# A shared last phase for prompt and sample, the diagonals of the norm emitted earlier, the first loads in another order, and the output tile around the products of v

**Trace summary.** One profiled execution on the slowest core, in us unless ns is written; L12 is line 12 of the kernel. 1 busy time (PEld: TensorE's weight loads), 2 busy tenths in 40 slices (PEclk: granted clock), 3 DMA queues, 4 the chain that ended last, 5 costly groups with the idle time before them and its releaser, 6 DMA issues.

```text
span 1525.9 us, 25485 instructions; the slowest of 8 cores (1506.9 to 1525.9 us)
## 1 busy us (share of the span) xinstructions
PE 1283.2 (84%) x7432; PEld 680.8 (45%) x7432; DVE 849.1 (56%) x2028; ACT 587.8 (39%) x1041; POOL 266.5 (17%) x446
## 2 busy tenths in 40 slices
PE   0325889888789989998999899989998897978877
PEld 0112445444435545554455445544554444444443
DVE  1433757564564656665665567556755666345454
ACT  1223333344623335433543354335433455232331
POOL 0000212221211112111221121112111202011120
PEclk9967999998999999999999999999999987779999
DMA  9692444864725445455654455545444513543655
GB/s 286 223 322 95 168 151 161 268 195 155 223 91 180 139 152 166 152 146 159 173 147 151 151 168 152 152 146 173 139 152 145 178 37 89 122 137 83 132 118 134
DMA packets 68969, 240.78 MB, mean 158 GB/s; under 512 B 7807, under 2 KB 9343, under 8 KB 63589
## 3 DMA queue, kind: packets, MB, share of 16 engines
q1 hardware_dynamic: 68261, 237.06, 50.9%
q0 software_dynamic: 576, 2.10, 0.9%
HBM read 202.54 MB, written 38.69 MB: 158 GB/s over the span
## 4 chain that ended last, share of the span: by engine, by line
PE 70%; DVE 12%; DMA 6%; issue 5%; ACT 4%; SPq 2%; POOL 1%; DVEq 0%; ACTq 0%; POOLq 0%
PE ps_f L660 40%; PE ps_f L735 15%; PE ps_f L656 6%; DMA sb_xb<-x 3%; PE ps_st L692 2%; DVE sb_W L1044 2%; DMA sb_wout<-wblk 2%; PE ps_o L708 1%; DVE sb_Call L1115 1%; PE ps_f L629 1%; PE ps_f L638 1%; DVE sb_E L1042 1%; PE ps_t L723 1%; DVE sb_stt L1126 1%; PE ps_o L704 1%
## 5 line engine op out<-in xcount | busy, mean ns | idle before, releaser
L660 PE MATMUL ps_f<-sb_hT,sb_ring 128*128 128x512 bf16 (+1 forms) x3456 | 773.9, 377 | 46.7 <-ACT sb_th L833 21.3
L660 PEld LDWEIGHTS ps_f<-sb_hT,sb_ring 128*128 128x128 bf16 x3456 | 330.7, 102 | 409.8 <-issue 136.7
L735 PE MATMUL ps_f<-sb_wout,sb_ycat 128*128 128x512 bf16 x1024 | 234.1, 383 | 0.6 <-ACT sb_gm L837 0.5
L1212 POOL TENSOR_TENSOR sb_stt<-sb_stt,sb_mhalf 128x1 f32<-128x1 f32 x132 | 91.2, 691 | 654.8 <-DVE sb_stt L1131 646.2
L735 PEld LDWEIGHTS ps_f<-sb_wout,sb_ycat 128*128 128x128 bf16 x1024 | 99.3, 99 | 119.5 <-issue 15.5
L656 PE MATMUL ps_f<-sb_ring,sb_hT 128*128 128x256 bf16 x1056 | 127.6, 276 | 2.1 <-ACT sb_kT L821 2.1
L856 ACT ACTIVATE sb_hn<-ps_o,sb_stt 128x256 bf16<-128x256 f32 x132 | 74.1, 561 | 139.8 <-POOL sb_stt L1214 124.4
L850 ACT ACTIVATE sb_Cbf<-sb_Call,sb_dLbc 128x514 bf16<-128x514 f32 x120 | 86.0, 717 | 94.9 <-DVE sb_Call L1115 80.6
L1206 POOL TENSOR_TENSOR sb_ycat<-sb_pooled,sb_szp 128x1024 bf16<-128x1024 bf16 x32 | 68.9, 2154 | 277.2 <-DVE sb_halo L1059 122.2
L1164 DVE TENSOR_TENSOR sb_tmp<-ps_f,sb_gate_bc 128x512 f32<-128x512 f32 x64 | 44.2, 690 | 125.1 <-PE ps_t L723 67.3
L656 PEld LDWEIGHTS ps_f<-sb_ring,sb_hT 128*128 128x128 bf16 x1056 | 103.8, 99 | 21.4 <-issue 3.4
(11 more groups left out here) (139 smaller groups left out, 1462.4 us busy)
## 6 DMA issues: line engine op xcount, KB each, us to landing
sb_ring<-scr SPq DMA_DIRECT2D x168, 512.0 KB, 4.9
sb_wout<-wblk SPq DMA_DIRECT2D x41, 1024.0 KB, 12.6
sb_xb<-x SPq DMA_DIRECT2D x66, 512.0 KB, 5.5
y<-sb_xb SPq DMA_DIRECT2D x33, 512.0 KB, 5.6
scr<-sb_ring SPq DMA_DIRECT2D x28, 512.0 KB, 9.4
sb_xreg<-xT SPq DMA_DIRECT2D x56, 256.0 KB, 3.7
sb_xreg<-st_Cn SPq DMA_DIRECT2D x4, 1028.0 KB, 6.5
Cn_o<-sb_xreg SPq DMA_DIRECT2D x4, 1028.0 KB, 11.5
```

What stands on the lines that cost most here:

```text
L660: i = pe.matmul(bk[:, 0:N], lhsT=w[:, kc * 256 + f * 128:kc * 256 + (f + 1) * 128], rhs=hv(h)[:, kc, 0:N], start=(kc == 0), stop=(kc == 7))
L735: i = pe.matmul(bk[:, 0:512], lhsT=yv(h)[:, ec, tt * 128:(tt + 1) * 128], rhs=wout[:, ec, nh * 512:(nh + 1) * 512], start=(ec == 0), stop= ...
L1212: g.tensor_tensor(out=q[:, 12:13], in0=q[:, 9:10], in1=mhalf[:], op=ALU.pow).then_inc(S["pool_done"], tick("pool_done", "hr", n))
```

**Old kernel.**

| | us |
|---|---|
| median of 3 runs | 1528.64 (1528.12 to 1601.17) |
| the profiled execution, its own time | 1527.62 |
| its span, slowest core (core 6) | 1525.9 |
| spans of the eight cores | 1506.9 to 1525.9 |
| TensorE busy | 1283.2 (84%) |
| VectorE, ScalarE, GpSimd busy | 849.1, 587.8, 266.5 |
| moved by DMA | 240.78 MB, mean 158 GB/s |

**Reference program.**

```
h   = rmsnorm(x, g_norm) * (1 + scale) + shift           # shift, scale, gate from c
u   = h @ w_in                                           # xp, zp, q, k, v, o, zm, ig, fg
y_pool = pool_mixer(xp) * silu(zp)                       # trailing means, windows 2/4/8/16
hm  = mlstm_sequence(q, k / 16, v, ig, log_sigmoid(fg))  # 4 heads of 256, state C, n, m
y_m = head_layernorm(hm) * g_head * sigmoid(o) * silu(zm)
x   = x + gate * (concat(y_pool, y_m) @ w_out)
y   = rmsnorm(x, g_final)                                # one layer, D = 1024
```

**Patch.** Six things change.

1. **Diagonals.** The four scalings of the identity leave the unit `rbc` and become a unit `dg`, one group of fillers earlier: group 5 instead of 6 for tiles 2 to 7, group 0 instead of together with `rbc` for tile 8 (whose `rbc` goes to group 1).
2. **First loads.** The four x loads of tile 0 go ahead of all staged weights. The fourth lands in `gate_bc`, as a fourth buffer. ScalarE squares them ahead of the first casts.
3. **Tile 1.** Its transposed x is loaded whole into the region of tile 0's (`xt1`, once tile 0's `ht` is done) instead of through three small buffers, and the x loads of tile 1 are issued right behind. Its norm moves behind the output gate's projection (o) of step 0, its diagonals, `rbc` and `ht` behind all projections of step 0.
4. **Output tile.** In phases from step 8 on the two halves of the output tile stand around the first product of v, where they stood around the products of q.
5. **Shared phase.** Steps 28 and 29, 30 and 31, and so on share one phase of five chunks: two prompt chunks, the sample chunk, two prompt chunks. Its fillers are one output tile and the projections of the next prompt step and the next sample step. The sample gets buffers of its own: q, k, gates in unused room of `hT[0]`, v and the row factors in new small tiles. The gate unit of tile 8 and the sample's first projection go to the end of phase 27.
6. **End.** Phase 34 holds output tiles (6,3), (7,0), (7,1) and (7,2), with (8,0) and (7,3) after its last chunk. The masks become bfloat16.

```diff
+        self.chunks = [(s, j) for s in range(28) for j in range(4)]
+        for s in range(28, 36, 2):
+            self.chunks += [(s, 0), (s, 1), (s + 1, 0), (s, 2), (s, 3)]
...
-            pr = a[:1] + pr[:2] + a[1:] + pr[2:4] + [ysq] + pr[4:7] + [fin] + pr[7:9] + [sty] + pr[9:]
+            pr = self.proj(s + 1 if s < 28 else s + 2)
+            seq = pr[:4] + a[:1] + pr[4:6] + a[1:] + pr[6:8] + [ysq] + pr[8:11] + [fin] + pr[11:13] + [sty] + pr[13:]
...
+        if s == 27:
+            seq += self.gate(8) + self.gate_rest(8, self.proj(29))
+        elif s >= 28:
+            seq += self.proj(s + 3)
...
+            o = [self.out(*ht) for ht in ((6, 3), (7, 0), (7, 1), (7, 2), (8, 0), (7, 3))]
...
+            between = [[("C", dict(n=n))]]
+            if self.steps[q][0] == 8:
+                between = [[("C", dict(n=n))] + [("sst", dict(s=q, n=n, j=1))], [("sst", dict(s=q, n=n, j=2))], [("sst", dict(s=q, n=n, j=3))]]
+            self.put(groups[2 * k], s, 2 * k, between)
...
-            if (s == s0 + 3 and g == 6) if h < 8 else (s == 27 and g == 0):
+            if (s == s0 + 3 and g == 5) if h < 8 else (s == 27 and g == 0):
+                out += [("dg", dict(h=h))]
+            if (s == s0 + 3 and g == 6) if h < 8 else (s == 27 and g == 1):
                 out += [("rbc", dict(h=h, u="a"))] + [("xst", dict(h=h, kc=kc)) for kc in range(3)]
...
+        if s >= 28 and g == 3:
+            out += [("CbfS", dict(s=s + 1))]
...
         add("begin")
+        for k in range(4):
+            self.units += self.nrm(0, k)
         for i in range(4):
             add("cast", i=i)
             add("ada", k=i)
-        for k in range(4):
-            self.units += self.nrm(0, k)
+        add("dg", h=0)
         add("rbc", h=0, u="a")
...
         for i in range(8, 11):
             add("cast", i=i)
+        add("xt1")
...
-        seq += [(0, self.nrm(1, i)) for i in range(4)]
-        seq += [(1, [("rbc", dict(h=1, u="a"))])] + [(0, [("xst", dict(h=1, kc=kc)) for kc in range(3)])]
-        seq += pr[6:10]
...
+        seq += pr[6:12] + [(0, self.nrm(1, i)) for i in range(4)] + pr[12:]
+        seq += [(0, [("dg", dict(h=1))]), (1, [("rbc", dict(h=1, u="a"))])]
+        seq += [(0, [("ht", dict(h=1, kc=kc))]) for kc in range(8)]
...
-                elif kind == "rbc":
+                elif kind == "dg":
                     h = a["h"]
...
                 if kind == "begin":
                     sp.dma_start(out=cT[:], in_=cT_d).then_inc(S["ld_c"], 16)
-                    for i in range(3):
+                    for b in range(4):
+                        xload(b)
+                    for i in range(4):
                         stage(i)
-                    for b in range(3):
-                        xload(b)
-                    stage(3)
...
+                elif kind == "xt1":
+                    sp.wait_ge(S["act_done"], at("act_done", "ht", 0, 7))
+                    for kc in range(8):
+                        sp.dma_start(out=xt0[:, kc * NT:(kc + 1) * NT], in_=xT_d[kc * 128:(kc + 1) * 128, NT:2 * NT]).then_inc(S["ld_xt1"], tick("ld_xt1", "all", by=16))
```

More of the change, by code:

```diff
@@ L189, in nrm, with end_chunk, fillers @@
         return [("nrm", dict(h=h, i=i, b=self.new_x("nrm", h, i)))]
-    def chunk_A(self, n):
-        self.add("A", n=n)
-    def phase(self, s):
+    def end_chunk(self, s):
+        return self.cid[(s, 3 if self.steps[s][0] < 8 else 0)]
+    def fillers(self, s):
         h, p = self.steps[s]
[L196 to L203, removed]
+        nxt = s + 1
+        seq, main = [], []
         if s == 1:
@@ L240, in phase @@
[L240 to L263, removed]
-            self.add("B", n=n)
[L265 to L268, removed]
-            self.add("sst", s=s, n=n, j=2)
-            self.put(groups[3], s, 3)
-            self.add("sst", s=s, n=n, j=3)
-            self.put(groups[4], s, 4)
-            self.add("stC", s=s)
-            self.put(groups[5], s, 5)
-            if nxt is not None:
-                self.add("A", n=n + 1)
-            self.put(groups[6], s, 6)
-            self.put(groups[7], s, 7)
@@ new lines, in fillers @@
+            pr = self.proj(nxt)
+            seq += pr[:1] + later[0:1] + pr[1:2] + later[1:2] + pr[2:4] + later[2:3] + pr[4:]
+        elif s >= 8:
+            a, ysq, fin, sty = self.out(h - 1, p)
+            pr = self.proj(s + 1 if s < 28 else s + 2)
+            seq = pr[:4] + a[:1] + pr[4:6] + a[1:] + pr[6:8] + [ysq] + pr[8:11] + [fin] + pr[11:13] + [sty] + pr[13:]
+        else:
+            seq = main + self.proj(nxt)
+        if s == 0 or (s < 28 and self.steps[nxt][1] == 0 and nxt >= 8):
+            g = self.steps[nxt][0]
+            seq = self.gate(g) + self.gate_rest(g, seq)
@@ L289, in split, with put @@
         return groups
-    def put(self, group, s, g, after_first=()):
-        pend = list(after_first)
+    def put(self, group, s, g, between):
         for kind, a in self.extra(s, g):
@@ L375, in lay_out @@
         add("A", n=0)
-        for s in range(len(self.steps)):
+        for s in list(range(29)) + [30, 32, 34]:
             self.phase(s)
@@ L891, in vector_program @@
             v.memset(onesf[:], 1.0)
-            for b in range(2):
+            for b in range(3):
                 v.memset(va[b][:, :, 256:257], 1.0)
```

226 lines of the change are left out of this document (124 added, 102 removed).

**Effect.** Faster: a run takes 4.5% less time than it did.

The kernel before takes 1528.38 us here (median of ten runs, 1513.43 to 1673.48), the changed one 1452.92 us (1449.97 to 1596.14). The ratio of the two is 0.9549, with a 95% interval of 0.9492 to 0.9605: faster. The forecast was 1446 us in a range of 1416 to 1474. In the profiled execution of the changed kernel (1472.3 us) cores 2 and 3 ran part of their work at a lower clock, so I read the trace on core 4, which is undisturbed in both kernels.

A forecast was written before the change was run, and what follows sets the result against it. TensorE's work was taken to bound the middle except for the diagonals' wait, loads the start, small stalls the end. Gains of 24, 48 and 10 us, 82 in all, off 1527.62 us led to 1446 us, range 1416 to 1474.

The forecast's parts named there:

- First loads: At the start: x loads in front and tile 1's reordering bring tile 1's gate unit forward; 24 us, bounds 14 and 30.
- The two halves: At the start: tile 0's `ht` beginning earlier, 13 us, and tile 1's loads and order, the rest of 24 us.
- Diagonals: Spreading matmul of tiles 2 to 8: TensorE's wait for VectorE's diagonals goes; 48 us, bounds 24 and 51.
- The three terms of the earlier trace rows: Middle tiles: 5.59 us of wait, 1.2 us of clock, 1.0 us of spreading matmul; 7.8 us a tile.
- The rival in which the wait moves: In the middle: T or a bank then waits for VectorE, half of 48 us returns, 1470 us; chance 0.10.
- T of the following chunk: After the diagonals: late next, waiting for the head ScalarE normalises; 2 us taken off, leaving 48.
- Output tile: Phases with the moved output tile: same work later, nothing waits; 0 us, bounds 4 better and 40 worse.
- the slack of the x load: Middle phases: 12 us of cover left before ScalarE's square needs x; if gone, 2 us a phase, chance 0.05.
- Shared phases: From phase 27 to the end: fewer small stalls in paired steps and the last phase; 10 us, bounds 0 and 20.
- The price of 2 us a pair: Shared phases: three state updates wait behind VectorE's pooling of xp; 2 us lost a pair.
- The low-clock stage: Core 6, 1226 to 1393 us, clock 0.80: if gone, 1431 us, chance 0.08; if doubled, 1461, chance 0.10.
- The "slower" case: Low clock covers the steady middle, tile 2 to 1226 us: 151 us more, 1597 us; chance 0.03.

The follow-up runs named there:

- f1: Changed kernel with the first blocks ahead of the x loads, the sums of squares behind the modulation's products, and three x buffers instead of four; 1473.80 us, ratio 0.9697.
- f2: Changed kernel with tile 1's sums of squares, diagonals and spreading matmul again ahead of the last eight products of step 0; 1466.64 us, ratio 0.9681.
- e7: Changed kernel with the first staged blocks again ahead of the first x loads and sums of squares behind the modulation's products; ratio 0.9571.
- e4: Changed kernel with the diagonals directly ahead of the spreading matmul again for tiles 2 to 8; 1498.60 us, ratio 0.9880.
- e1: Kernel before with only the diagonals moved half a period ahead of the spreading matmul for prompt tiles; 1474.64 us, ratio 0.9744.
- e8: Changed kernel with the output tile at the head in phases 8 to 26 and the sample's state updates spread in shared phases; 1428.15 us, another run 1431.13.
- e2: Changed kernel with the gate's whole chain on VectorE one weighted unit later for tiles 2 to 7; 1452.27 us, ratio 0.9569.
- e3: Changed kernel with the output tile at the head of the phase again for phases 8 to 27; 1435.04 us, ratio 0.9457.
- e5: Changed kernel with only the first part of the gate's chain one weighted unit later for tiles 2 to 7; 1440.44 us, ratio 0.9489.
- e6: Changed kernel with the output tile at the head only in gate phases 11, 15, 19 and 23; 1440.19 us, ratio 0.9510.
- the first four experiments: The runs e1, e2, e3 and e4, each measured on one chip beside the kernel before; 1474.64, 1452.27, 1435.04 and 1498.60 us.
- f3: e8 plus a large product between the sample's small ones and the next sample's states loaded half a phase earlier; ratio 0.9353.

**Why the prediction was right or wrong.**

**First loads: 24 told, 23.2 measured** (first state product from 150.40 to 127.16). The two halves were told as 13 and 11; undone one by one they give back 13.5 (f1) and 14.0 (f2). That this is more than the sum may mean that the two overlap, but kernels with the same start differ by up to 4 us (e7), so it isn't shown. `ht` of tile 0 begins at 49.89 (told: near 51), tile 1's gate unit at 127.90, where 128.7 was told; the last x tile is squared at 114.26, where 113 was told as its landing. What mattered was what the prediction had named: the fourth x load no longer queued behind blocks 4 to 7, and the projections out of the way. The order of the first three x loads and the blocks, which stands in the change as well, moved nothing (e7). The queue moved 316 GB/s from 50 to 90 us of core 4, close to the 311 of the earlier trace rows and below the 327 of my bound, although the DMA engines were busy 1.00 of that stretch. The Trainium skill's limit of about 358 GB/s ("DMA: Bandwidth & Descriptors", section Specifications) was not reached there; the highest slice of the changed kernel's page has 323.

**Diagonals: 48 told, 48.0 measured** (e4 against the changed kernel on core 4; 45.7 by the medians), and 8.2 us a tile where 7.8 was told (e1). Of the 48.0, 38.1 lie in phases 8 to 26, where 39 was told. 5.2 lie in phases 0 to 7, whose length differs by 4.6 us (325.6 in e8, 330.2 in e2) between kernels that are alike there, so tile 2's share isn't shown by itself. The three terms of the earlier trace rows, the wait, the clock and the matmul itself, all came. The rival in which the wait moves is out: what took gain back was another part of the change. The "T of the following chunk" that I named as late next did not wait: no wait for `hn` (the normalised head) over 0.1 us stands in the second phase of tiles 2 to 6, so nothing shows its 2 us.

**Output tile: 0 told, 17.1 lost** (e3 against the changed kernel). This is the step that failed. It lay within my bounds (4 better, 40 worse), but I put 0, and for a wrong reason. My whole working was the slack of the x load; that slack held, for ScalarE's last wait for x is at 422 us, ahead of the phases in which the output tile moved. I counted the groups' weights for TensorE and did not look at what else is placed by counting: the chain of the gate, on VectorE. Its queue order was the thing to compare. Some 2.5 us of each gate phase are the chain ahead of A's operands (e5), most of the rest is the first phase of a tile. For that phase's 0.8 to 1.0 us the trace shows a second thing that moved along: VectorE's last operation on an output tile now runs beside GpSimd's power, which takes 1.46 us there instead of 0.55 (rows at the end). The head behind the power is late, and the transpose waits 0.5 to 0.9 us for it in each first phase, and 0.6 to 0.9 in each gate phase. In e6 the power is fast again in the gate phases, and three of their four waits are gone. No run moved that operation alone.

**Shared phases: 10 told, 7.1 measured** (phase 27 to the end: 297.7 us before, 290.6 in e4, whose diagonals are late as before; the changed kernel's other 4.8 belong to the sample's diagonal). The 7.1 also hold the output tile's move from phase 27 on and the masks in bfloat16, which no run took apart: e3, with the output tile at the head in phase 27 too, is 2.3 us slower there. The price of 2 us a pair for the state updates behind the pooling was 2.16 in each of three pairs and 2.08 in the last, and e8 shows the cause. Idle time from phase 27 to the last product is 36.2 us on core 4 (276.98 us less 240.78 busy) after 45.2 before; I had said 25 after 35.5. The fall of 9.0 is about the 10.5 told, the level was wrong: the earlier trace rows begin at 1226, 12 us behind the start of phase 27, which hides 4.1 us of idle time, and I had read them on core 6, which at its low clock idles 39.6 us from phase 27 on where core 4 idles 45.2.

**The low-clock stage** was left in the forecast. It was the rival with 0.08 that came true in most runs: without the failed step the time would have been 1435 (e3), and with the stage and the failed step together it is the 1469 of two runs. The "slower" case, the stage over the whole middle, did not happen in the runs compared: from phase 8 to 27 the clock of core 4 is 1.00, with TensorE busy 677.14 of 708.45 us. Over part of the middle it did, on cores 2 and 3 of the profiled execution (0.81 from 437 to 597 us), which I had put down as a sign of being wrong. The peak-current limiter that the Trainium skill ("TensorE: Matmul & The Clock Gate", section Seeing it yourself) says holds while dense matmuls last would have shown there first; on these cores the trace doesn't agree. The run of 1596.14 us, with four cores of one die at a mean of 0.82 to 0.83, looks like that rule and took the time told for the "slower" case (1597); no trace of it was kept. The stage is also no constant of the kernel before: beside the first four experiments six of its runs took 1514.98 to 1517.67 us with no core over 10 us longer than the others. What starts it stays open.

**What to carry to other kernels.**

When a filler is moved in a hand-written order, list what else is placed relative to it by a count or a weight, and compare the instruction order of every in-order engine, not only of the one that the filler runs on: a 5.5 us chain on VectorE changed sides with one operand pair and cost 12 us over the kernel. Undo each part of a change alone before believing a total, since a total that comes out right can be two misses of opposite sign. Take levels (idle time, a period) from an undisturbed core, and the forecast of the median from how often the disturbed stage occurs in several runs.

**What the runs showed of the hardware.**

GpSimd's one-element power (L1223; L1226 in e3) takes longer in one order of the same work than in another. In a middle tile of the changed kernel and of e3, by line (count, busy, mean ns, idle before):

```profile
L1223 POOL TENSOR_TENSOR sb_stt<-sb_stt,sb_mhalf 128x1 f32<-128x1 f32 x16 | 12.9, 808 | 74.6 <-DVE sb_stt L1142 68.5 <-DVE sb_dLbc L1034 6.0
```

```profile
L1226 POOL TENSOR_TENSOR sb_stt<-sb_stt,sb_mhalf 128x1 f32<-128x1 f32 x16 | 9.8, 615 | 62.5 <-DVE sb_stt L1145 60.3 <-DVE sb_dLbc L1037 2.2
```

The timelines show what stands beside it, in the changed kernel an operation of VectorE on 128x1024 elements (L1185, the end of an output tile), in e3 nothing of that size:

```profile
634.83 1.27 DVE L1185 SCALAR_TENSOR_TENSOR sb_xb<-sb_xb,sb_yss,sb_gfin 128x1024 f32<-128x1024 f32 x1
635.05 1.46 POOL L1223 TENSOR_TENSOR sb_stt<-sb_stt,sb_mhalf 128x1 f32<-128x1 f32 x1 [0.16 <-DVE sb_stt L1142]
637.10 0.56 ACT L866 ACTIVATE sb_hn<-ps_o,sb_stt 128x256 bf16<-128x256 f32 x1 [3.76 <-POOL sb_stt L1225]
```

```profile
631.77 0.55 POOL L1226 TENSOR_TENSOR sb_stt<-sb_stt,sb_mhalf 128x1 f32<-128x1 f32 x1 [0.16 <-DVE sb_stt L1145]
```

On core 4 between 455 and 1140 us the changed kernel has 14 powers of 1.46 us, all beside L1185; e6, with the output tile at the head in four phases, has 10; e1 and e3 have none over 0.97. Not every slow power holds TensorE up: the second phase of a tile takes the same time with and without. Spans on GpSimd are rough.

The low-clock stage has no fixed place: it takes cores 2 and 3 from 437 to 597 us of the changed kernel's profile (clock 0.81), core 6 from 1230 to 1389 us of that of before (0.79), cores 4 and 5 from 434 to 595 us of that of f3 (0.81). Each time it lasts some 160 us.
